# Chunk 0's inverse between the products of the own stage, a split norm, an earlier first key, and a finer table of ticks

**Trace summary.** One profiled execution on the slowest core, in us unless ns is written; L12 is line 12 of the kernel. 1 busy time (PEld: TensorE's weight loads), 2 busy tenths in 40 slices (PEclk: granted clock), 3 DMA queues, 4 the chain that ended last, 5 costly groups with the idle time before them and its releaser, 6 DMA issues. The chain is left out here.

```text
span 1468.5 us, 38233 instructions; the slowest of 8 cores (1446.6 to 1468.5 us)
## 1 busy us (share of the span) xinstructions
PE 1327.6 (90%) x15813; PEld 1177.1 (80%) x15813; DVE 977.5 (67%) x1510; ACT 794.8 (54%) x1439; POOL 556.4 (38%) x484
## 2 busy tenths in 40 slices
PE   2899999989889999976989999999999999999997
PEld 2788888878767778875878888898887777998886
DVE  5337887787788634246666777777776645777776
ACT  3456767766655421322657777777765425544443
POOL 2013323332455331733435445445445320243332
PEclk9999999999999999997899999999999999999998
DMA  6413553456588664257161221221311108355550
GB/s 163 108 52 101 123 112 93 107 123 98 130 151 195 166 167 135 79 151 230 49 190 62 89 90 60 89 89 60 132 59 40 45 30 241 90 173 173 175 170 29
DMA packets 152057, 169.62 MB, mean 116 GB/s; under 512 B 8830, under 2 KB 134990, under 8 KB 151886
## 3 DMA queue, kind: packets, MB, share of 16 engines
q1 hardware_dynamic: 151886, 167.18, 42.3%
HBM read 115.11 MB, written 52.04 MB: 114 GB/s over the span
## 5 line engine op out<-in xcount | busy, mean ns | idle before, releaser
L1691 ACT ACTIVATE u<-bank_inv 128x512 f16<-128x512 f32 (+1 forms) x192 | 111.0, 597 | 78.1 <-PE bank_inv L1927 77.4
L1750 DVE CAST_PREDICATED t<-masks_memory,bank_inv 128x512 f16<-128x512 uint32 x128 | 91.3, 713 | 83.7 <-PE bank_inv L1943 78.6
L574 POOL TENSOR_TENSOR arena<-arena 128x256 f32<-128x256 f32 x64 | 52.0, 812 | 238.8 <-ACT arena L715 187.3
L2144 POOL TENSOR_TENSOR w_split<-w_raw,w_split 128x1024 fp32r<-128x1024 f32 x22 | 77.7, 3531 | 160.7 <-ACT w_split L2260 160.7
L1070 PE MATMUL pK<-mix_even,weights 128*128 128x256 f32 x768 | 116.3, 304 | 15.0 <-issue 14.7
L1070 PEld LDWEIGHTS pK<-mix_even,weights 128*128 128x128 f32 x768 | 103.9, 197 | 19.3 <-issue 15.1
L1070 PE MATMUL pK<-mix_odd,weights 128*128 128x256 f32 x768 | 118.0, 305 | 1.1 <-POOL mix_odd L583 0.9
L1070 PEld LDWEIGHTS pK<-mix_odd,weights 128*128 128x128 f32 x768 | 104.4, 197 | 5.8 <-POOL mix_odd L583 2.1
L1591 POOL TENSOR_TENSOR x_sum<-x 128x512 f32<-128x512 bf16 x32 | 37.0, 1157 | 186.2 <-ACT x L1691 186.2
L1579 POOL TENSOR_TENSOR tT<-att_b,masks_memory 128x1024 f16<-128x1024 f32 x32 | 76.3, 2386 | 54.2 <-DVE att_b L1808 54.2
L1750 DVE CAST_PREDICATED tT<-masks_memory,bank_inv 128x512 f16<-128x512 uint32 x128 | 90.0, 703 | 5.3 <-PE bank_inv L1943 5.3
(11 more groups left out here) (310 smaller groups left out, 3782.1 us busy)
## 6 DMA issues: line engine op xcount, KB each, us to landing
scratch_rows<-arena SPq DMA_DIRECT2D x64, 386.0 KB, 4.4
w_raw<-in_ffn_w_in_dram SPq DMA_DIRECT2D x44, 512.0 KB, 5.2
first_rows<-scratch_rows SPq DMA_DIRECT2D x16, 772.0 KB, 5.2
rows<-scratch_rows SPq DMA_DIRECT2D x16, 772.0 KB, 5.1
w_raw<-in_ffn_w_out_dram SPq DMA_DIRECT2D x22, 512.0 KB, 6.0
xb<-in_x_dram SPq DMA_DIRECT2D x8, 1024.0 KB, 13.8
y_normed<-y_both SPq DMA_DIRECT2D x8, 1024.0 KB, 13.2
y_both<-y_normed SPq DMA_DIRECT2D x7, 1028.0 KB, 12.5
```

Source lines behind the costliest of these rows:

```text
L574: G.tensor_tensor(out_rows[i][:, :, SA:SA + C], kk[i][:, :].rearrange("q (c t) -> q c t", t=C), ex[i][:, PRE, :, 0:C], ALU.mult).then_inc( ...
L1691: nc.scalar.activation(out, in_, ACT.Copy, scale=scale).then_inc(took["act"][chain_of[name]][g], 1)
L1750: V.copy_predicated(halves_of_heads(table, m, part), halves(mask.bitcast(u32), m, part).unsqueeze(1).to_broadcast([P, GH, HC // m, m]), b. ...
L2144: nc.gpsimd.tensor_tensor(split(f % 2, LO, OUT), raw[slot(f)][:, OUT, :], split(f % 2, HI, OUT).bitcast(f32), ALU.subtract).then_inc(w_lo_ ...
```

**Old kernel.**

| what | value |
|---|---|
| median of 3 runs | 1472.23 us |
| the profiled execution's own time | 1470.26 us |
| span of its slowest core, core 2 | 1468.5 us (cores: 1446.6 to 1468.5) |
| TensorE busy (matmul) | 1327.6 us, 90% |
| VectorE busy | 977.5 us, 67% |
| ScalarE busy | 794.8 us, 54% |
| GpSimd busy | 556.4 us, 38% |
| granted TensorE clock, core 2 | 0.971 |

**Computes.**

```python
y = rms_norm(h, norm_g[i, 0])
xx = shift_right(y, 1) - y
xr, xw, xk, xv, xa, xg = (y + xx * mu[c] for c in range(6))
r, k, v = xr @ w_rkv[0], xk @ w_rkv[1], xv @ w_rkv[2]
w = -softplus(-(w0 + tanh(xw @ w1) @ w2)) - 0.5
decay = exp(-exp(w)); a = sigmoid(a0 + (xa @ a1) @ a2); g = sigmoid(xg @ g1) @ g2
kk = (k * k_k).reshape(B, S, H, N)
kk = kk / maximum(norm(kk, axis=-1, keepdims=True), 1e-12)
k = k * (1 + (a - 1) * k_a)
def step(state, (r, w, k, v, a, b)):                # a = -kk, b = kk * a
    sa = einsum('bhij,bhj->bhi', state, a)
    state = state * w[:, :, None, :] + sa[..., None] * b[:, :, None, :] + v[..., None] * k[:, :, None, :]
    return state, einsum('bhij,bhj->bhi', state, r)
# y: group norm, bonus, gate g, w_o; h = h + rms_norm(y); conv_ffn; h = h + rms_norm(...)
```

**Change tried.**

- The DMA of the first tokens is issued ahead of the small rows of constants, the weight panels behind them. The first tile's shift and blend come in halves, and the first key product starts on the first half; the high and low parts of weight panels 4 to 7, the second part of the rate weights and the mean of the next tokens move from ahead of the key slots into slots 0 to 4.
- The spread of the inverse norms over a head's rows was a float32 product. Now the inverse is split into a rounded high part in rows 0 to 31 and a low part in rows 32 to 63 of one tile, and one rounded product adds both.
- The inverse of chunk 0 leaves the recurrence. It runs in the own stage, its fills between parts of the own products, in PSUM banks that the own stage gives up (four in all for the inverse; the own results have one bank each where they had two). Its tiles and methods move to classes that both stages use, and the rows of chunk 0 load at the start of the own stage.
- The recurrence has new tables, 128 ticks to a period, with entries of their own for `tT`, `m_lo` and `z`, and `Y` makes its state products for all pairs before the masked ones.

```diff
 @block.sync                      # fill_constants
+    first_loads(sp)
     lots = [(G0, a["norm_g"][0, 0, :]), (W0, a["rwkv_w0"][0, :]), (A0, a["rwkv_a0"][0, :]),
...
-                first_loads(sp)
+                more_loads(sp)
...
                 def invert_norms(tt):
                     dve.wait_ge(norm_root, CREDIT + tt + 1)
-                    V.reciprocal(rn[tt % 2][:, :], rn[tt % 2][:, :]).then_inc(rn_ready, 1)
+                    V.reciprocal(rn, rn).then_inc(rn_inverse, 1)
+                    dve.wait_ge(rn_inverse, CREDIT + tt + 1)
+                    dve.wait_ge(spread, CREDIT + KC * (tt - 1))
+                    split = rn_split[tt % 2]
+                    V.tensor_copy(split, rn).then_inc(rn_high, 1)
+                    dve.wait_ge(rn_high, CREDIT + tt + 1)
+                    low = slice(LOW_ROWS, 2 * LOW_ROWS)
+                    V.tensor_tensor(split[low, :], rn[low, :], split[low, :].bitcast(f32), ALU.subtract).then_inc(rn_ready, 1)
...
-                    T_.matmul(pB[:, 0:T], spread_of[:, p, :], rn[tt % 2][:, :], start=True, stop=True).then_inc(spread, 1)
+                    T_.matmul(pB[:, 0:T], spread_rounded[:, p, :], rn_split[tt % 2], start=True, stop=True).then_inc(spread, 1)
...
-                pe.wait_ge(mix_lo, CREDIT + 2 * (tt + 1))
+                pe.wait_ge(mix_lo, CREDIT + (half + 1 if n == 0 else 2 * (tt + 1)))
...
                     if keys_of:                       # ScalarE, a slot of the key stage
                         tt, p = keys_of
+                        if n == 1:
+                            square_x(1)
+                        if n == 2:
+                            root_x(1)
                         if p == 2:
                             take_hidden(tt)
+                        if n < 4:
+                            high_panel(4 + n)
+                        if n == 4:
+                            high_wa2()
                         take_k(tt, p)
...
+        inverse_at = {"b": 0, "tT": 1, "m16": 1, "m_lo": 2, "t": 5, "u2": 7, "w2": 8, "wT2": 8, "u4": 10, "w4": 11, "wT4": 11,
+                      "u8": 13, "w8": 14, "wT8": 14, "u16": 16, "w16": 17, "wT16": 17, "u32": 19, "w32": 20, "wT32": 20,
+                      "u64": 22, "wT64": 23}
+        BEGIN = (6, 14)                               # project_own
+        R_PARTS, HID_PARTS = 4, 2
+        parts_of = [("hid", 0, n) for n in range(HID_PARTS)]
+        for p in range(KC):
+            parts_of += [("r", p, n) for n in range(R_PARTS)] + [("g", p, 0), ("v", p, 0), ("bonus", p - 1, 0)]
+        parts_of += [("bonus", KC - 1, 0)]
+
+        def all_parts(do_own, do_inverse):
+
+            for n, part in enumerate(parts_of):
+                do_own(*part)
+                for g in range(Inverse.NG):
+                    for name, at in inverse_at.items():
+                        if BEGIN[g] + at == n:
+                            do_inverse(name, g)
...
+                load_first(nc, sp, 0)                 # the queue, own stage
                 sp.dma_start(v_tok, v_dram[FIRST:NCH, :, :].rearrange("n q d -> q n d")).then_inc(v_loaded, 16)
                 load_wr(2)
+                load_first(nc, sp, 1)
                 load_wr(3)
                 for p in range(KC):
-                    if p == 4:
-                        load_first(nc, sp)
...
-        inverse_at = {"b": 0, "m16": 2, "t": 8, "u2": 15, "w2": 22, "wT2": 23, "u4": 25, "w4": 29, "wT4": 30, "u8": 33,
-                "w8": 35, "wT8": 36, "u16": 39, "w16": 42, "wT16": 45, "u32": 46, "w32": 52, "wT32": 53, "u64": 56,
-                "wT64": 59}
-        solve_at = {"z0": 19, "r0": 23, "d0": 28, "r1": 37, "d1": 42, "zn": 47, "k": 56, "tok": 65, "rhs_k": 71, "rhs":
-                76}
-        PERIOD = 64
-        OFFSETS = (0, 32)
+        inverse_at = {"b": 2, "tT": 4, "m16": 21, "t": 22, "u2": 30, "w2": 39, "wT2": 42, "m_lo": 48, "u4": 51,
+                      "w4": 61, "wT4": 63, "u8": 67, "w8": 69, "wT8": 73, "u16": 75, "w16": 83, "wT16": 87,
+                      "u32": 93, "w32": 100, "wT32": 106, "u64": 110, "wT64": 119}
+        solve_at = {"z0": 34, "r0": 43, "d0": 58, "r1": 73, "d1": 85, "zn": 95, "z": 105, "k": 118, "tok": 131,
+                    "rhs_k": 143, "rhs": 151}
+        PERIOD = 128
+        OFFSETS = (0, 64)
...
-                        if 0 <= i < NI:
+                        if 0 < i < NI:
                             for name in inverse_steps[tick]:
                                 do(name, i, g)
...
                     elif name == "Y":
                         wait_taken(pe, g, i, "rk")
+                        out = by_pair(b[:, 0, :])
                         for p in range(GP):
-                            out = by_pair(b[:, 0, :])[:, p, :]
-                            T.matmul(out, z[g][:, p, :, :].rearrange("p e d -> p (e d)"), owns[i - FIRST][:, g * GP + p, SR:SR + C],
-                                     start=True, stop=False, skip_group_check=True)
+                            T.matmul(out[:, p, :], z[g][:, p, :, :].rearrange("p e d -> p (e d)"),
+                                     owns[i - FIRST][:, g * GP + p, SR:SR + C], start=(p == 0), stop=False, skip_group_check=True)
+                        for p in range(GP):
                             for of, att, last in (("U", att_rb, False), ("V", att_rk, True)):
```

More of the change, by code:

```diff
@@ L956, in _, with low_late_panel @@
                     low_panel(p)
-                for p in range(4, KC):
+                def low_late_panel(p):
                     dve.wait_ge(wk_hi, p + 1)
@@ L1192, in project_own @@
         hid = weights.split[:, at_small + 11 * T:at_small + 13 * T].rearrange("q (x t) -> q x t", x=2)
-        assert at_small + 13 * T <= 2 * KC * D
-        pR = [ps("pR0"), ps("pR1")]; pG = [ps("pG0"), ps("pG1")]; pT = [ps("pT0"), ps("pT1")]; pB = ps("pB"); pH = ps("pHg")
+        assert at_small + 13 * T <= SLOTS * PARTS * D
+        banks = [c.enter_context(nc.psum_tensor(f"bank{g}_first", [P, 2, 512], f32)) for g in range(Inverse.NG)]
+        pR, pG, pT, pB = ps("pR"), ps("pG"), ps("pT"), ps("pB")
+        pH = pG
         credited = []
@@ L1211, in project_own, with wait_filled, wait_taken @@
         GATE, REC = 0, 1
+        cleared_att, cleared_u = sem("cleared_att"), sem("cleared_u")
+        fills = Inverse.fills()
+        nth_fill = {name: n + 1 for n, (name, e) in enumerate(fills)}
+        nth_took = {name: [e for _, e in fills[:n + 1]].count(fills[n][1]) for n, (name, e) in enumerate(fills)}
+        taker = dict(fills)
+        def wait_filled(eng, g, i, name):
+            if i == 0:
+                eng.wait_ge(signals.filled[Inverse.INV][g], CREDIT + nth_fill[name])
+        def wait_taken(eng, g, i, name):
+            eng.wait_ge(signals.took[taker[name]][Inverse.INV][g], CREDIT + nth_took[name])
+        inverse = Inverse(nc, k, masks, own.shared, banks, signals, wait_filled, wait_taken, lambda eng, g, i, name: None)
+        inverse_at = {"b": 0, "tT": 1, "m16": 1, "m_lo": 2, "t": 5, "u2": 7, "w2": 8, "wT2": 8, "u4": 10, "w4": 11, "wT4": 11,
[14 more added lines that the diff above has]
+                            do_inverse(name, g)
         with nc.Block() as block:
@@ L1246, in low_wr, with do_own @@
                      .then_inc(wr_lo, 1)
+                for t in own.shared.u16:
+                    G.memset(t, 0.0).then_inc(cleared_u, 1)
                 for i in range(ROW_SLOTS):
                     G.memset(rows[i][:, 0, :], 0.0).then_inc(padded, 1)
-                for p in range(1, KC):
-                    low_wr(p)
+                low_wr(1)
+                def do_own(kind, p, n):
+                    if kind == "r" and n == 0 and 0 < p < KC - 1:
+                        low_wr(p + 1)
+                all_parts(do_own, lambda name, g: inverse.on_pool(pool, name, 0, g))
             @block.scalar
@@ L1346, in _ @@
                     i = p % 2
                     f = slice(p * P, (p + 1) * P)
-                    pe.wait_ge(wr_lo, CREDIT + p)
-                    pe.wait_ge(r_taken, CREDIT + p - 1)
-                    for q in range(KC):
-                        for j, (x, y_) in enumerate(PASSES):
-                            mm = T_.matmul(pR[i][:, 0:T], wr[i][x][:, q, :], mix[REC][y_][:, q, :],
-                                           start=(q == 0 and j == 0), stop=(q == KC - 1 and j == 2))
-                    mm.then_inc(r_made, 1)
@@ new lines, in do_inverse, with __init__, with_odd, before_recurrence @@
+                def do_inverse(name, g):
+                    if name == "b":
+                        pe.wait_ge(signals.rows_loaded[0][g], CREDIT + 32)
+                    inverse.on_pe(pe, name, 0, g, rows_first[:, g * Inverse.GP:(g + 1) * Inverse.GP, :])
+                all_parts(do_own, do_inverse)
+class InverseTiles:
+    FLOATS = 7 * 1024
+    def __init__(self, part):
+        by_head = lambda at: part(at, 1024).rearrange("p (h t) -> p h t", t=C)
```

(36 more changed lines are left out.)

575 lines of the change are left out of this document (333 added, 242 removed).

**After the run.** Change in run time: -1.3%.

Run in turn with the kernel before, the changed kernel takes 0.9874 of its time, with a 95% interval of 0.9826 to 0.9922; executions in which one die ran at a lower clock than the other are left out of the ratio. Of 1472.23 us that is a gain of 18.6 us (11.5 to 25.6 us), to 1453.7 us. The four executions took 1446.59, 1455.89, 1460.96 and 1463.18 us. The profiled one, of 1460.96 us, has a span of 1459.2 us on its slowest core, again core 2, at a granted clock of 0.960; the cores lie between 1424.9 and 1459.2 us, 1446.6 and 1468.5 us before.

The account below looks back on a forecast made before the run. The prediction took TensorE to bound the kernel except at its two seams. Gains of 8 (start), 6 (spread), 13 (seam) and 8 us (tables and Y) made 35 us, so 1472 - 35 = 1437 us, range 1417 to 1460 us.

Parts of the forecast that it names:

- the likeliest case: Whole kernel: faster than the kernel before by over 2%, given a chance of 0.61.
- start: Program start to first sum: earlier tokens, a half-tile product and panels moved into slots give back about 8 us.
- spread: Key stage: 64 shorter inverse-norm products save 13 us at most; 6 us counted, as VectorE gets two more operations per tile.
- seam: Own stage to recurrence: 29 us of chunk 0's inverse go, against about 12 us of fills and 4 us stalls; net 13 us.
- tables and Y: Recurrence: a better order over some 14 periods, about 1.1 of 30 us idle, gives 8 us together with the shorter Y.
- The strongest way to the other side: Recurrence and own stage: table waits 2.5 us longer in each of 15 periods, own stage stalls 10 us more; near 1484 us.
- its second half: Own stage: stalls by 10 us more at single banks and late panels.

**Why the prediction was wrong.**

1437 us was forecast, in a range of 1417 to 1460 us, and the ratio puts the kernel at 1453.7 us. The range held it and so did the direction, but the gain was 18.6 us and not 35 us, and the likeliest case, faster by over 2%, did not come. On a second chip the same kernel gained 24.7 us (ratio 0.9832, 0.9804 to 0.9861). The sum was 8 us (start) + 6 us (spread) + 13 us (seam) + 8 us (tables and Y).

**The main cause: moving chunk 0's inverse gave nothing, since it cost the own stage what it saved the recurrence.** With the inverse put back into the recurrence, and all else as changed, the stretch from the own stage's first product to the last product of Y took 553.0 and 551.8 us in two profiles, against 554.0 and 555.8 us with the move (medians over the cores), and the ratio to the kernel before was 0.9872 (0.9826 to 0.9919) beside 0.9832 on the same chip, after 0.9818 beside 0.9874 in the first pair: no gain of 13 us in either. The own stage is 24.9 us longer with the inverse in it, the rest up to Y 23.1 us shorter without (25.8 and 21.5 us in the second pair). What the change did gain came from its other parts: 8 to 9 us at the start, 12 us from the new table of ticks, 4 us from the shorter Y, and about 5 us from the spread.

**The seam, 13 us forecast, was mis-sized on both sides, and this is the step that failed.**

- The saving was taken as the whole 29 us between chunk 0's and chunk 1's first inverse fill. It was 23.1 us. Chunk 1's first inverse fill comes 10.4 us after the last own product. Of these 4.2 us are the change of stage, which the kernel before has too. The other 5.9 us, on core 2, are 2.1 us of chunk 0's remaining products and a wait of 3.8 us for the rows of chunk 1. Their DMA is issued as the recurrence starts, as before, when chunk 0's inverse covered it; every core now waits 3.4 to 4.1 us, and the forecast had no term for it. TensorE's clock falls to 0.50 (1.2 GHz) behind the barrier as before, whichever chunk's work comes first, but stays there for 17.1 us and not 29.0 us (median over cores).
- The cost was put at 12 us of products, an estimate for which it gave no row, and 4 us of stalls. The own stage grew by 27.7 us (40.8 to 68.5 us). 2.8 us of that are there with no fill in it, and a wait of 2.6 us for the values, loaded behind chunk 0's rows, is most of them. Of the other 24.9 us, TensorE was busy for 56.8 us against 39.7 us, 17.1 us more, and idle for 12.6 us against 4.6 us, 8.0 us more. The stretch had the equivalent of 15.4 us at half clock, against 8.0 us; at most half of the 7.4 us between them, 3.7 us, is work that only ran slower, which leaves at least 13.4 us for the products. The 12 us were near; of the idle time half was in the sum, of the clock nothing.
- The added idle time is TensorE waiting for the inverse's own steps: 5.6 us for VectorE and 2.6 us for ScalarE (median over cores; neither wait is there without the fills). The longest single piece is VectorE held up while GpSimd works. GpSimd now has the first tables and low parts of the inverse beside its own stage's weights, 30.0 us of work where it had 18.0 us. In the changed kernel's timeline on core 2 (start us, length us, what):

```profile
658.60 2.38 POOL L1589 TENSOR_TENSOR xb<-weights_plain,masks_memory 128x1024 f16<-128x1024 f32 x1 [1.95 <-DVE weights_plain L1630]
658.75 4.69 DVE L1399 TENSOR_SCALAR weights_plain<-weights_plain,vec 128x2 f32<-128x2 f32 x2
...
660.92 2.37 POOL L1330 TENSOR_TENSOR weights<-arena,weights 128x1024 fp32r<-128x1024 f32 x1
663.25 2.17 POOL L1594 TENSOR_TENSOR weights_plain<-weights_plain 128x1024 f16<-128x1024 f32 x1
663.36 2.47 DVE L1402 SCALAR_TENSOR_TENSOR weights_plain<-weights_plain,vec 128x2 f32<-128x2 f32 x2
665.75 0.48 DVE L1411 TENSOR_TENSOR weights_plain<-weights_plain,keys_t 128x2 f32<-128x2 f32 x2
666.16 1.32 DVE L1644 CAST_PREDICATED xb<-masks_memory,bank_first 128x512 f16<-128x512 uint32 x2
666.93 0.61 PE L1672 MATMUL bank_first<-xb,weights_plain 128*128 128x64 f16 x8 [4.59 <-DVE xb L1644]
```

  Three GpSimd operations stand end to end from 658.60 to 665.42 us. Two pairs of small VectorE operations in that time took 4.69 and 2.47 us, where later pairs of the same lines took 0.47 and 0.61 us. The inverse's own VectorE step stands behind them in order, and TensorE waits 4.59 us for it. The clock from 663 to 668 us was 0.63. The Trainium skill, page "SBUF — State Buffer", section "Who interferes with whom", says that VectorE and GpSimd share a pair of ports, which a VectorE operation needs in a two-port mode, or with two inputs in SBUF beside a GpSimd operation that reads SBUF; whoever issues first has the pair for the whole instruction, and the other is fully blocked. The trace agrees: three of these four VectorE operations took 2.25, 2.53 and 2.07 us where the same ones took 0.21, 0.34 and 0.21 us 11 to 15 us later, and each ended 0.02 to 0.15 us after a GpSimd operation did. The fourth, with no GpSimd operation beside it, took its usual 0.47 us.
- Two kernels bear this out in part. With the steps of the inverse farther apart, the waits for ScalarE between them fell from 2.6 to 0.2 us, but TensorE was still idle for 11.6 us, with the longest wait for VectorE whole at 4.8 us and 1.3 us of waiting for GpSimd. With GpSimd's low parts made last and the values loaded first, the longest wait for VectorE was 2.7 us, the wait for the values 0.9 us at most and the own stage 66.2 us, but up to 2.5 us went to waiting for chunk 0's rows and up to 1.5 us to GpSimd. So each piece can be moved, and neither order got rid of more than 2.6 us of the stage.

**The spread, 6 us forecast, gave about 5 us in its own stage.** With the product made float32 again the key stage took 4.4 us longer on the same chip (574.8 against 570.4 us from the first sum to the own stage) and the stretch up to the last key product 5.8 us longer. Product by product the saving was 0.15 us, not the 0.20 us allowed at most, or 9.6 us in all, and a part of it went back into waits, as forecast: TensorE's three largest waits on one core grew from 21.8 to 29.6 us, and the granted clock there fell from 0.99 to 0.96. In the first profile of the changed kernel this gain cannot be seen (374.6 us in the median core, where the six other profiles with the rounded spread have 366.0 to 369.5 us), and that scatter may be why the first ratio is the poorer one. The quickest core of that profile had 365.3 us. Whether the 5 us are a gain of the whole kernel stays open: in both profiles with the float32 spread the recurrence was about 4 us quicker, and the two ratios on one chip, 0.9866 and 0.9832, are not told apart.

**The start, 8 us forecast, gave 9 us** (first sum at 41.6 us, 50.5 us before), by the mechanism named: on core 2 the wait of 6.58 us ahead of the first sum is gone, and the first product starts at 29.11 us instead of 32.39 us. What held the first product was not ScalarE alone, as the forecast read it: the row of before names nothing for the 14.73 us, and the 10.10 us left in the changed kernel end with VectorE's part of a weight panel. No run took this part alone; the same figure, 41.6 to 42.4 us, stands in all nine profiles that have it.

**Tables and Y, 8 us forecast, gave 16 us.** With the old tables put back, the stretch over 14 chunks took 418.0 us against 405.6 us, 12.4 us or 0.9 us for each chunk. The waits for ScalarE and GpSimd between the steps of the inverse, 11.6 us over this stretch with the old tables, are what went. The forecast took the idle of 1.13 us in 30 us for what an order could give, which over 14 periods of 27.6 us is about 15 us, an estimate, but counted on 8 us together with Y. Y's own stretch was left out of that reading: its stretch went from 73.6 to 69.6 us, also with the old tables (69.5 us).

The strongest way to the other side, a table that makes TensorE wait longer, did not happen; its second half came in size, though only in part as stalls: the own stage grew by 27.7 us where 16 us were allowed.

With the measured terms the sum is 8 + 5 - 4 + 16 = 25 us, near the second chip's 24.7 us; the - 4 us are the seam, from 74.9 to 79.2 us. The first comparison's 18.6 us lies below it, and so does the key stage of its profile, which shows 1 us and not 5 us.

**What to carry to other kernels.**

Work moved under another stage costs its products there, at that stage's clock, plus the waits of its chain of steps; price the engines that serve both (here VectorE behind GpSimd), and not only the one whose idle time is to be filled. Ask too what the moved work covered where it stood: here a load behind a barrier came into the open, 3.8 us that no engine's busy time shows. The clock fell behind the barrier whichever work came first. Where an engine already waits within a stage, a shorter operation on it turns in part into longer waits and a lower clock, and one profile of each kernel may not be enough to see what is left.

**What the runs showed of the hardware.**

- Three GpSimd operations in a row (6.8 us) held two pairs of small VectorE operations for 4.69 and 2.47 us, ten and four times what such pairs took elsewhere: each of three VectorE operations waited for the end of one GpSimd operation.
- The cores of one execution differ by up to 23 us in the key stage: in the first profile of the changed kernel, first sum to last key product took 365.3 to 388.5 us. Between the quickest and the slowest core 14.5 of the 23.2 us are idle time of TensorE, and the clock was 0.96 on the one and 0.94 on the other. TensorE waited 0.4 and 14.8 us for one ScalarE step (`pZw`, line 1161), and ScalarE 19.3 and 36.5 us ahead of its line 717, which waits for a store to DRAM among other things; the profile names that store for a part of the wait on the quick core and nothing for the rest. Why the waits differ was not tried and stays open. That the change makes the kernel scatter more is not shown: its first four executions lie 16.6 us apart, but on the second chip its four and the kernel before's eight both lie within 7.5 us.
- An edit of the key stage alone moved the recurrence. With the float32 spread, from chunk 1's first inverse fill to the last chunk's took 402.3 and 401.8 us in two profiles, where the six others with the new tables have 405.2 to 406.2 us. This is no effect of the products, which are the same there. The idle time ahead of the inverse's products for which the profile names no cause is 2.2 and 2.6 us in the two, 3.6 to 6.0 us in the six (medians over cores); what lies behind it was not found.
